# Two weight products turned round: tokens stationary, 512 weight columns moving, residual kept as rows

## The diff under test

Only the out and the down products, the residual and the last norm change. In a group, the 512 weight columns of one input tile (128 channels) now move, and the stationary operand is a tile of activations.

- Prompt: for each input tile and each half of 128 tokens, three matmuls of 512 fp32r columns into a bank of its own (`prompt`). Two banks per group, alternating between two pairs.
- Samples: their activations `xs_t` (32 tokens) are kept whole in fp32 and multiplied with the raw fp32 weights (`samples`). Four input tiles are put on four column groups of 32 columns of the array, each writing 32 partitions of a bank `mixer`; so each bank holds four partial sums, which are added later by a matmul with a 0/1 matrix `tok4`. Such a block of four stands ahead of every four blocks and waits until all four are split.
- The residual `x2` is kept as rows of tokens (`x2`, and `x2s` for the samples), loaded by SP as rows. It is transposed for `f` by TensorE between blocks of the next group (`turn_f`, 16 times; the last four in the first up group), and ScalarE squares what GpSimd adds.
- Weights are transferred 512 columns wide; a transfer also waits until TensorE has multiplied the raw weights that it overwrites (`rows`).
- ScalarE's table load for Exp and Ln is moved from the end of the out stage to its start.
- The last norm works on rows: GpSimd and VectorE weigh `x2`, ScalarE squares with a sum, samples come from `sum_samples`; the transposes back go. In the last four blocks the first half of the tokens is finished ahead of the second.

The core of it on TensorE:

```diff
-                pe_group(i + q_out, i + g_out, mix_hi, mix_lo, ring=8, x_last=br_d.before(4))
+                rows_group(i + q_out, i + g_out, i, mix_hi, mix_lo, visits=visits, x_last=br_d.before(4))
...
+                def samples(b):
+                    pe.wait_ge(lo_ready, 16 * q + (b0 + b + 4))
+                    for r in range(4):
+                        _, s, j = where(b0 + b + r, n < 16, False)
+                        last = mm(s_bank[r * TS:(r + 1) * TS], xs_t[:, b + r], raw[:, s, 4 * j:4 * j + 4].rearrange("p k n -> p (k n)"),
+                                  start=b == 0, stop=b == n - 4)
+                    return last
+                def prompt(j, h):
+                    cc = slice(h * P, (h + 1) * P)
+                    hi, lo = wide(whi, whi2, b0 + j), wide(wlo, wlo2, b0 + j)
+                    mm(p_bank[h], x_hi[:, j, cc], hi, start=j == 0, stop=False)
+                    mm(p_bank[h], x_lo[:, j, cc], hi, start=False, stop=False)
+                    return mm(p_bank[h], x_hi[:, j, cc], lo, start=False, stop=j == n - 1)
+                for b in range(0, n, 4):
+                    if x_last and b == n - 4:
+                        pe.wait_ge(*x_last)
+                    done = samples(b)
...
+                    for j in range(b, b + 4):
+                        for h in range(2):
+                            done = prompt(j, h)
+                        done.then_inc(blocks, 1)
+                        if j in visits:
+                            visits[j]()
+            def turn_f(t):
...
+                for h in range(2):
+                    turn(bank[:, h * P:(h + 1) * P], x2[:, n, h, kk], P)
+                mm(bank[:, TP:T], x2s[:, n, kk], tok4[:], start=True, stop=True).then_inc(*ot_t.done(f"f{t}"))
...
+                def sum_samples(i):
...
+                    mm(pm[0:TS, 1], tok4[:], x2s[:, i], start=True, stop=True).then_inc(*y_t.done(f"s{i}"))
```

On the other engines (SP's transfers, ScalarE's table, VectorE's additions and the order at the end):

```diff
+            def rows(src, k, nk, n, s, s0, ready, read=None):
+                sp.wait_ge(lo_ready, ready)
+                if read is not None:
+                    sp.wait_ge(blocks, read)
+                sp.dma_start(raw[:, s, 0:4 * nk].rearrange("p (k c) n -> p k (c n)", c=4),
+                             src[:, k + nk * s0:k + nk * (s0 + 1), n]).then_inc(landed[s], 16)
...
+            for c, half, done in ((0, 0, y_d.after("z00")), (2, 0, y_a.after("zs")), (0, 1, y_d.after("z01")),
+                                  (1, 0, y_d.after("z10")), (1, 1, y_a.after("z11"))):
...
+            nc.scalar.preload_act_table_set(EXP_LN)
             for n in range(3, 7):
                 split_hi(q_out, n, 8)
...
+                    tt(one(xs_t, 4 * i + m), mix_b[:, m, TP:T], mix_a[:, m, TP:T], ALU.add)
+                    tt(mix_b[:, m, 0:TP], mix_b[:, m, 0:TP], mix_a[:, m, 0:TP], ALU.add).then_inc(*br_d.done(f"s{m}"))
...
+            def rows_p(q_, done, i, h):
+                dve.wait_ge(blocks, 16 * q_ + done)
+                tt(x2[:, i, h], x2[:, i, h], ps[:, 2 * (i % 2) + h], ALU.add).then_inc(bank_free, 1 + h)
...
+            weigh_s(3)
+            rows_p(q, at - 2, 3, 0)
+            weigh(0)
+            scale(0, 0, fin_p.after("y11"))
+            rows_p(q, at, 3, 1)
+            weigh(1)
+            dve.wait_ge(*fin_p.after("y21"))
+            scale(0, 1, y_d.after("w30"))
+            scale(1, 0, fin_p.after("y11"))
```

More of the change, by code:

```diff
@@ L379, in build @@
         pl_t, pl_a = Steps(sem("last_p_pe"), "tr"), Steps(sem("last_p_act"), "r")
[L380 to L384, removed]
+        fin_p = Steps(sem("final_pool"), "y00 y01 y10 y11 y20 y21")
+        y_t = Steps(sem("y_pe"), "s0 s1 s2 s3")
+        y_a = Steps(sem("y_act"), "q00 q01 qs0 q10 q11 qs1 q20 q21 qs2 qs3 lns exps q30 ln0 exp0 zs q31 ln1 exp1 z11")
+        y_d = Steps(sem("y_dve"), "ws0 ws1 ws2 b1 b2 b3 bs1 bs2 bs3 ws3 w30 z00 w31 z01 z10")
         def seqs(ap, step, lo, hi):
@@ L799, in _ @@
             pool.wait_ge(*mt.before(H))
+            pool.wait_ge(*ma.before(H))
             pool.wait_ge(cs_out, 32 * H)
+            pool.memset(x2s[TS:2 * TS], 0.0).then_inc(consts, 1)
+            pool.wait_ge(consts, N_CONST + 1)
+            pool.memset(x2s[2 * TS:], 0.0).then_inc(consts, 1)
+            pool.wait_ge(consts, N_CONST + 2)
             pool.memset(ssq[:], 0.0).then_inc(consts, 1)
[L802 to L814, removed]
+            pool.wait_ge(consts, N_CONST + 3)
+            for t in TILES:
+                pool.wait_ge(*ot_a.after(f"sq{t}"))
+                if t:
+                    pool.wait_ge(*ot_p.after(f"a{t - 1}"))
+                pool.tensor_tensor(ssq[:], ssq[:], sqt[:, t % 2], ALU.add).then_inc(*ot_p.done(f"a{t}"))
             g, g0 = g_ffn, 0
@@ L1134, in _ @@
             for n in range(3, 7):
                 split_hi(q_out, n, 8)
[L1136 to L1146, removed]
-                                         scale=wn[:, 1, bass.ds(4 * i + m, 1)]).then_inc(*ot_a.done(f"hi{m}"))
-                group(split_hi, i + q_out, [(0, residual)] + column_tiles(evacuate), ring=8)
@@ new lines, in _, with norm @@
+            for t in range(12, KT):
+                f_upper(t)
+            for t in range(12, KT):
+                f_square(t)
+            def norm():
+                act.wait_ge(*n2_t.after("sum"))
+                nc.scalar.activation(r2[:], pm[:, 0, 0:T], ACT.Ln, bias=eps[:], scale=1.0 / D).then_inc(*n2_a.done("ln"))
+                act.wait_ge(*n2_a.after("ln"))
+                nc.scalar.activation(r2[:], r2[:], ACT.Exp, scale=-0.5).then_inc(*n2_a.done("exp"))
+                nc.scalar.preload_act_table(ACT.Silu)
@@ L1675, in _, with up @@
+            for t in range(12, KT):
+                f_lower(t)
             q, g0 = q_ffn, 0
             for c, n in enumerate(CHUNKS):
-                def up(i, tail_next):
+                def up(i, tail_next, first=False):
                     r = i + g0
@@ L1709, in gate @@
                         if m == 0:
+                            if first:
+                                dve.wait_ge(*n2_a.after("exp"))
                             old_rows(0, "og")
@@ L1767, in _ @@
[L1767 to L1776 removed]
+            q, at = q - TAIL, 4 * TAIL * 4
@@ new lines, in turn_weights @@
+            def turn_weights():
+                pe.wait_ge(fw_in, 16)
+                for j in range(FC):
+                    last = turn(pm[:, 1, j * 2 * FT:(j + 1) * 2 * FT], fw_rows[:, j], 2 * FT)
+                last.then_inc(*n2_t.done("w"))
+            for i in range(4):
+                visits = {4 * k + 2: lambda t=4 * i - 4 + k: turn_f(t) for k in range(4)} if i else {1: turn_weights}
+                rows_group(i + q_out, i + g_out, i, mix_hi, mix_lo, visits=visits, x_last=br_d.before(4))
@@ L2230, in _ @@
-                q, g = q + n, g + 4
+                for i in range(4):
+                    tail = n == TAIL
+                    visits = {2 * n: lambda: last_rows(4 * c + i) if i < n else last_rows_p()}
+                    if tail and i:
+                        visits[2] = lambda: sum_samples(i - 1)
+                    if tail and i == 3:
+                        visits[4 * n - 1] = lambda: sum_samples(3)
+                    rows_group(q if tail else q + i, g + i, i, u_hi, u_lo, b0=4 * n * i if tail else 0, n=4 * n, visits=visits,
+                               x_last=x_last, s_free=up_d.after("ov", g0 - 1) if i == 0 else None, last=tail and i == 3)
```

425 lines of the change are left out of this document (217 added, 208 removed).

## The computation

```python
h = rmsnorm(x) ; proj = h @ w_in                  # 2048 -> 12,320 columns
mixed = sigmoid(gate_a)*y_a + sigmoid(gate_b)*y_b # y_a, y_b: two token mixers, w_branch_a, w_branch_b
x = x + mixed @ w_out                             # "out product":  2048 -> 2048
h = rmsnorm(x) ; u = causal_conv(h @ w_up)        # 2048 -> 2 * 5632
x = x + (silu(u_gate) * u_val) @ w_down           # "down product": 5632 -> 2048
y = rmsnorm(x)                                    # last norm, its weight norm_final_w
```

## The kernel as it stood

| what | value |
|---|---|
| median of 3 runs (lowest, highest) | 1947.4 us (1947.0, 1947.58) |
| the profiled execution: time, span | 1946.71 us, 1944.8 us |
| mean granted TensorE clock | 0.996 |
| busy: TensorE matmuls, weight loads | 1901.3 us (98%), 1856.2 us (95%) |
| busy: VectorE, ScalarE, GpSimd | 1203.5, 931.6, 169.4 us |
| moved from and to memory | 306.6 MB, 158 GB/s over the span |

### Its profile

How to read it: one execution, slowest core, us unless ns; L and a number is a source line. 1 busy time by engine, 2 the same in 40 slices (tenths; PEclk the granted TensorE clock), 3 DMA queues, 4 the chain that set the end, 5 groups by cost and what they waited for, 6 DMA issues and landing times.

```text
span 1944.8 us, 39096 instructions
## 1 busy us (share of the span) xinstructions
PE 1901.3 (98%) x14356; PEld 1856.2 (95%) x14356; DVE 1203.5 (62%) x2486; ACT 931.6 (48%) x1859; POOL 169.4 (9%) x332
## 2 busy tenths in 40 slices
PE   9999999999999999999999999999999999999996
PEld 8899999999999999999999999999999999999996
DVE  5766666566645656656655667654567664466742
ACT  5555455545534444455544544443444443454553
POOL 3001111011100110100022000000000000000021
PEclk9999999999999999999999999999999999999998
DMA  8555445545556666655756566555666656556552
GB/s 223 147 136 148 130 131 158 138 133 147 135 154 171 182 167 179 173 160 161 206 152 182 154 162 165 159 163 160 175 164 163 168 157 174 158 151 174 156 155 70
DMA packets 572609, 308.20 MB, mean 158 GB/s; under 512 B 10532, under 2 KB 567740, under 8 KB 572492
## 3 DMA queue, kind: packets, MB, share of 16 engines
q1 hardware_dynamic: 531943, 281.50, 53.2%
q10 hardware_dynamic: 40548, 25.13, 4.5%
HBM read 293.58 MB, written 13.02 MB: 158 GB/s over the span
## 4 chain that ended last, share of the span: by engine, by line
PE 91%; DVE 4%; ACT 2%; issue 2%; ACTq 0%; DMA 0%; DVEq 0%; POOL 0%; POOLq 0%
PE products L1806 28%; PE products L1808 27%; PE products L1807 27%; PE mixer L1787 3%; PE mixer L1917 1%; PE mixer L1923 1%; ACT w_hi L578 1%; DVE x_xt L1492 1%; DVE w_lo L585 1%; PE products L1991 0%; PE products L1965 0%; PE mixer L1869 0%; ACT conv_out L932 0%; PE mixer L2021 0%; PE products L1792 0%
## 5 line engine op out<-in xcount | busy, mean ns | idle before, releaser
L585 DVE TENSOR_TENSOR w_lo<-w_raw,w_hi 128x512 fp32r<-128x512 f32 x1037 | 718.9, 708 | 645.7 <-ACT w_hi L578 642.9
L578 ACT ACTIVATE w_hi<-w_raw 128x512 fp32r<-128x512 f32 x1037 | 628.2, 626 | 601.9 <-PE products L1808 573.4
L1806 PE MATMUL products<-h_hi,w_hi 128*128 128x288 f32 x1536 | 476.5, 310 | 0.1
L1807 PE MATMUL products<-h_lo,w_hi 128*128 128x288 f32 x1536 | 453.1, 295 | 0.0
L1808 PE MATMUL products<-h_hi,w_lo 128*128 128x288 f32 x1536 | 452.5, 295 | 0.0
L1806 PE MATMUL products<-f_hi,w_hi 128*128 128x288 f32 x1408 | 416.9, 296 | 0.0
L1807 PE MATMUL products<-f_lo,w_hi 128*128 128x288 f32 x1408 | 415.4, 295 | 0.0
L1808 PE MATMUL products<-f_hi,w_lo 128*128 128x288 f32 x1408 | 414.5, 294 | 0.0
L1806 PEld LDWEIGHTS products<-h_hi,w_hi 128*128 128x128 f32 x1536 | 289.2, 188 | 14.5 <-issue 10.4
L1807 PEld LDWEIGHTS products<-h_lo,w_hi 128*128 128x128 f32 x1536 | 289.1, 188 | 0.5
L1808 PEld LDWEIGHTS products<-h_hi,w_lo 128*128 128x128 f32 x1536 | 288.9, 188 | 0.0
(11 more groups left out here) (463 smaller groups left out, 2237.1 us busy)
## 6 DMA issues: line engine op xcount, KB each, us to landing
w_raw<-in_w_in SPq DMA_DIRECT2D x95, 1024.0 KB, 6.0
w_raw<-in_w_up SPq DMA_DIRECT2D x88, 1024.0 KB, 5.8
w_raw<-in_w_down SPq DMA_DIRECT2D x32, 1024.0 KB, 5.8
w_raw<-in_w_out SPq DMA_DIRECT2D x16, 1024.0 KB, 6.8
w_raw<-in_w_down SPq DMA_DIRECT2D x16, 768.0 KB, 4.8
w_raw<-in_w_branch_a SPq DMA_DIRECT2D x8, 1024.0 KB, 5.3
w_raw<-in_w_branch_b SPq DMA_DIRECT2D x8, 1024.0 KB, 5.3
S_sample<-in_state_gdn_S ACTq DMA_DIRECT2D x8, 512.0 KB, 7.7
```

Of the source, the lines that this page charges most:

```text
L578: nc.scalar.activation(ring_slot(whi, whi2, n, ring), raw[:, s % slots, 4 * j:4 * j + 4], ACT.Copy).then_inc(hi_ready, 1)
L585: nc.vector.tensor_tensor(ring_slot(wlo, wlo2, n, ring), raw[:, s % slots, 4 * j:4 * j + 4], ring_slot(whi, whi2, n, ring).bitcast(F32), A ...
L1806: mm(out, w_hi, x_hi, start=start, stop=False)
L1807: mm(out, w_hi, x_lo, start=False, stop=False)
```

## Timing with the edit

The kernel now needs 0.85% more time.

The changed kernel takes 1963.2 us (median of four runs, 1962.5 to 1965.2) against 1947.2: a ratio of 1.0085, 95% interval 1.0069 to 1.0101, so it is slower by 0.85%. The forecast was 1952.9, slower by 0.3%; the time lies inside its range, 10.3 us above its value. The profiled execution took 1965.17 us with a span of 1963.4; it is the longest of the four runs, and all that follows on stages is against it.

The account below looks back on a forecast made before the run. TensorE was taken to bound the kernel. Out +7.6 (with first up), down stages +0.9, +2.6, +0.5 and end -6.1 gave +5.5 us: 1952.2 profiled, 1952.9 median; whole range 1934 to 1970, likeliest case's own 1946 to 1959.

Parts of the forecast that it names:

- the likeliest case: Whole kernel: a wide product takes 226.5 ns, 1952.9 us for the median; own range 1946 to 1959, chance 0.46.
- the middle of three readings: Out and down products: 226.5 ns for 512 columns, between 215 and 236.3, taking 13 ns extra for each product.
- The wide product: Out and down stages: 1440 products of 512 columns replace 2880 of 288, at 226.5 ns each.
- the reading by columns: Wide products: the excess grows with the columns, 236.3 ns each, adding 14.1 us, 1967; chance 0.28.
- The sample block: Out and down stages: four fp32 matmuls on four column groups cost 1.19 us, 60 blocks 71.4 us.
- The wait ahead of the out stage: Start of out: TensorE stands 5.7 us until blocks 0 to 3 are split.
- The half clock behind the wait: Out stage: the clock falls to half for 3.5 us after TensorE's wait, 1.7 us lost.
- The wait in the first down stage: Second sample block of the first down stage: waits 1.0 us for VectorE's split of block 7.
- The end: After the last product: scaling till T + 4.8, last issue T + 5.2, end T + 9.0 against 15.08, -6.1 us.
- the reading with a fixed part: Wide products: 13 ns on top for each product whatever its width, 226.5 ns for 512 columns; chance 0.46.
- the reading that hides the excess: Wide products: the excess disappears behind the longer stream, 215 ns each, saving 16.6 us, 1936; chance 0.21.
- serial column groups: Sample blocks: column groups work one behind another, 60 x 2.6 us more, 2109; chance 0.05 shared with waits at most blocks.

Follow-up runs that it names:

- the product in halves: Each 512-column product cut into two of 256 columns, against the changed kernel: 1973.9 us.
- leaving blocks out: The changed kernel without the products of 44 of its 60 sample blocks, only the first of each group kept, their waits kept too: 1912.7 us.
- the four blocks in a row: The changed kernel with sample blocks waiting only for raw weights and put at their group's start, except the last in a stage's first group: 1941.0 us.
- the end with both halves together: The changed kernel with the last four input tiles going to both token halves in turn, not first to one half: 1967.2 us.
- the norm earlier: The changed kernel with the norm's sum one product block earlier in the first up group and the turned old rows one more: 1960.9 us.
- the raw wait: The changed kernel with sample blocks waiting only for raw weights, and each input tile's wide products for that tile's split: 1953.7 us.
- the two versions built on it: Sample blocks also moved to their group's start, 1941.0 us; then also earlier weight loads and last samples finished before the last prompt rows, 1937.35 us.

## Looking back

### Why the prediction was right, and where it was off

The sign and the mechanism were right: the forecast's own sum said that wide products and sample blocks together cost more than the narrow products, and that the end gives some of it back. The size was not: 16.0 us by the medians where 5.5 were forecast. The 1963.2 us lie outside the likeliest case's own range (1946 to 1959) and inside the whole one only, which had been stretched towards the rivals. And the sign hung on a choice that was partly luck: the middle of three readings, between two of which the rows did not decide; under 222.7 ns for a wide product the same sum forecasts a faster kernel.

The profiled execution was forecast at 1952.2 and took 1965.2; the 13 us are these terms, stage by stage (us; for the first up stage, what it is longer than before):

```
stage        forecast  measured   difference, and from what
out           119.0     122.1     +3.1  wide products 1.9, half clock 2.7 for 1.7
first up       +1.7      +2.3     +0.6
first down    107.6     112.8     +5.2  wide products 1.9, wait 3.05 for 1.0, half clock 1.4
second down   106.7     108.4     +1.7  wide products 1.9
third down     84.7      86.2     +1.5  wide products 1.4
end             9.0       9.8     +0.8
```

- **The wide product** was mis-sized most: 226.5 ns forecast, 231.4 measured, 1440 x 4.9 = 7.1 us. Of the three readings of the 12.9 ns on top of 288 columns, I took a fixed part per product and the bare columns at 2.4 GHz. The truth lies between that and the reading by columns: 7 ns fixed, the rest with the columns, as the product in halves showed. The Trainium skill, page "TensorE: Matmul & The Clock Gate", section "Back-to-back issue gap", has columns / 2.4 + 2.5 ns for an isolated matmul; that gives 109 and 216 ns for 256 and 512 columns, and the runs have 119 and 231, so for this type the measurement decides against it, as it had at 288.
- **The sample block** was right: 1.19 us forecast from an fp32 product on two row groups, 1.20 in the timeline, 1.15 to 1.19 by leaving blocks out. Its parts were nearly right too: 0.86 for the passes, 0.34 (0.33) for the change. The page "TensorEngine Tiling (Array Packing)", section "Key Properties", of the Trainium skill says that a change of tiling mode drains the engine; the four blocks in a row agree and put that price, with the weight load it lays bare, at 0.34 us.
- **The wait ahead of the out stage** was right (5.7, measured 5.75). Its 0.4 us for two small additions, for which the prediction had no row, came out near it, at 0.45: ScalarE is past the last `mix_hi` 959.96 - 957.29 = 2.67 us after the stage's start before, and 960.70 - 957.58 = 3.12 after. The half clock behind the wait was twice as long as the 3.5 us of the earlier trace rows that I had carried over.
- **The wait in the first down stage** failed in size: 1.0 forecast, 3.05 measured, with a half clock that I had charged only at the other place. I took VectorE's splits from the kernel before, from 1282.94 on the earlier trace rows, 7.0 us after the stage's start; after, they begin at 1296.73, 9.2 us after it, since VectorE starts the first up chunk later and doesn't make up all of it. I had priced the transposes that move there, and not followed what waits for the norm behind them. The two new waits add up to 8.8 us, close to the 10 at which the prediction called itself wrong.
- **The end** was right in its parts: scaling till T + 5.06 (4.8), last issue T + 5.55 (5.2), 4.2 us to land (3.5).
- What came, 231.4 ns, lies midway between the reading with a fixed part (226.5, chance 0.46) and the reading by columns (236.3, chance 0.28); the reading that hides the excess was ruled out, and so were serial column groups (eight records within 1.07 us).

Left open: why TensorE at full clock needs 0.44 ns and not 0.417 for a column of this type, and what decides the length of a half-clock stretch.

### What to carry to other kernels

A product regrouped for wider moves saves only its fixed part: here 7 ns in 133, while the rows that no longer fit beside it must be paid as products of their own. So price the remainder (the 32 samples) before the bulk, per tile, and count the changes between two kinds of product as a term, since putting them together was worth 12 to 13 us here, where the whole loss was 16. And a wait for the last of several split tiles spends as many tiles of the ring's lead: let each product wait for just the form of the data that it reads.

### What the runs showed of the hardware

- fp32r products with a weight load each start 119, 133 and 231 ns apart for 256, 288 and 512 columns: about 7 ns and 0.44 ns a column. At half clock they start 240 and 427 ns apart for 288 and 512 columns, which are the bare columns at 1.2 GHz: what is on top shows at full clock alone.
- Fp32 products on four column groups run fully beside each other: four of 512 columns cost 0.86 us, two passes of 0.43, which is what one alone would take by the earlier trace rows (512 / 288 x 0.242).
- Nearly equal waits were followed by different clocks. In four kernels with one order of work on TensorE around it, waits of 3.05, 3.2, 3.15 and 1.90 us ahead of the same sample block were followed by half clock for 3.4 us (0.3 of them still in the wait), for over 5.9 us, and twice by none. The windows behind the third and the fourth of them, of the end with both halves together and of the norm earlier:

```profile
1297.50:1301.00 3.50, 3.49 (x19) 2.20 (x20) 2.49 (x5) 1.95 (x4) 0.00 (x0) 1.00 0.00 0
```

```profile
1294.60:1298.00 3.40, 3.40 (x18) 2.15 (x19) 2.40 (x5) 1.94 (x4) 0.00 (x0) 1.00 0.00 0
```

So what a wait costs in clock can't be carried from one place to another as a number; here it was 0 to 2.7 us. Where the wait was taken away, with the raw wait and the two versions built on it, the clock stayed full there.
